# Another place and another shape of uneven column cuts in split-precision matmuls

**Trace summary.** How to read it: one execution, slowest core, us unless ns; L and a number is a source line. 1 busy time by engine, 2 the same in 40 slices (tenths; PEclk the granted TensorE clock), 3 DMA queues, 4 the chain that set the end, 5 groups by cost and what they waited for, 6 DMA issues and landing times. The chain is left out here.

```text
span 3600.8 us, 71968 instructions
## 1 busy us (share of the span) xinstructions
PE 3513.5 (98%) x27356; PEld 3343.2 (93%) x27356; DVE 1803.4 (50%) x2599; ACT 1540.2 (43%) x2207; POOL 203.1 (6%) x207
## 2 busy tenths in 40 slices
PE   8999899999999999979999999999999999999997
PEld 7888799999999989879899898998999999999997
DVE  5455553333333454365565565555655544545544
ACT  3455433333333333354454544544545434434433
POOL 1000000000000000040010010100101000100100
PEclk9999999999999999989999999999999999999999
DMA  5111323223332322256575565655655545554543
GB/s 192 36 51 39 135 94 99 93 94 122 96 98 94 123 94 84 94 195 210 185 237 193 192 230 186 232 195 194 228 192 198 188 156 180 190 167 154 184 160 124
DMA packets 158043, 540.81 MB, mean 150 GB/s; under 512 B 23480, under 2 KB 23520, under 8 KB 157920
## 3 DMA queue, kind: packets, MB, share of 16 engines
q1 hardware_dynamic: 129440, 467.72, 39.4%
q0 software_dynamic: 23872, 62.99, 5.0%
q10 hardware_dynamic: 4608, 8.39, 0.6%
HBM read 515.54 MB, written 45.48 MB: 156 GB/s over the span
## 5 line engine op out<-in xcount | busy, mean ns | idle before, releaser
L302 DVE TENSOR_TENSOR wl<-wraw,wh 128x1024 fp32r<-128x1024 f32 x884 | 1082.6, 1225 | 1309.2 <-ACT wh L298 1290.2
L298 ACT ACTIVATE wh<-wraw 128x1024 fp32r<-128x1024 f32 x884 | 934.5, 1058 | 1138.1 <-PE ps L316 1130.5
L316 PE MATMUL ps<-exh,wh 128*128 128x240 f32 (+3 forms) x3588 | 1017.9, 284 | 4.8 <-issue 4.8
L316 PE MATMUL ps<-exh,wl 128*128 128x240 f32 (+3 forms) x3584 | 1017.4, 284 | 3.4 <-issue 3.2
L316 PE MATMUL ps<-exl,wh 128*128 128x240 f32 (+3 forms) x3584 | 1017.5, 284 | 0.4 <-issue 0.4
L316 PE MATMUL ps<-xs,wh 128*128 128x256 f32 x5248 | 820.8, 279 | 2.4 <-DVE qAl L746 2.0
L316 PEld LDWEIGHTS ps<-xs,wh 128*128 128x128 f32 x5248 | 698.2, 189 | 12.5 <-issue 8.5
L316 PEld LDWEIGHTS ps<-exh,wh 128*128 128x128 f32 x3588 | 676.3, 189 | 5.7 <-issue 5.3
L316 PEld LDWEIGHTS ps<-exh,wl 128*128 128x128 f32 x3584 | 675.7, 189 | 3.8 <-issue 3.8
L316 PEld LDWEIGHTS ps<-exl,wh 128*128 128x128 f32 x3584 | 675.9, 189 | 1.7 <-issue 1.5
L316 PE MATMUL ps<-xs,wl 128*128 128x256 f32 x2624 | 513.8, 277 | 0.0
(11 more groups left out here) (318 smaller groups left out, 3511.2 us busy)
## 6 DMA issues: line engine op xcount, KB each, us to landing
wraw<-in_w_expert SPq DMA_DIRECT2D x676, 512.0 KB
wraw<-in_w_main SPq DMA_DIRECT2D x208, 512.0 KB
hT<-in_xT POOLq DMA_DIRECT2D x2, 2048.0 KB, 10.4
h_d<-hT POOLq DMA_DIRECT2D x2, 2048.0 KB, 10.0
hT<-h_d POOLq DMA_DIRECT2D x2, 2048.0 KB, 13.8
xrow_d<-rows ACTq DMA_DIRECT2D x16, 256.0 KB, 2.0
hrow_d<-rows ACTq DMA_DIRECT2D x16, 256.0 KB, 3.1
yraw<-y_d POOLq DMA_DIRECT2D x4, 768.0 KB, 7.8
```

Source lines behind the costliest of these rows:

```text
L298: act.activation(wh[:, j], wraw[:, j], ACT.Copy).then_inc(hi_done, 1)
L302: dve.tensor_tensor(wl[:, j], wraw[:, j], wh[:, j].bitcast(F32), ALU.subtract).then_inc(lo_done, 1)
L316: mm = pe.matmul(out[:, s], a, b[:, s], start=first and part == 0 and c == 0, stop=last and part == 2 and d == n)
```

**Timings so far.**

| | before |
|---|---|
| median of 3 runs | 3603.76 us (3602.58 to 3603.97) |
| the profiled execution's own time | 3602.58 us |
| its span | 3600.8 us |
| mean granted TensorE clock | 0.991 |
| PE busy (matmul) | 3513.5 us, 98% of the span, 27356 instructions |
| PEld busy (weight load) | 3343.2 us, 93%, 27356 instructions |
| DVE busy | 1803.4 us, 50% |
| ACT busy | 1540.2 us, 43% |

**Computes.**

```python
h = h + mixer_ab(rmsnorm(h, g1), w_in, rel_a, sinks, w_out, t5_bias)
h = h + dense_swiglu(rmsnorm(h, g2), wg, wu, wd)
...
h = h + mixer_c(rmsnorm(h, g1), w_in, vg, ws, bs, w_out)
h = h + moe_swiglu(rmsnorm(h, g2), wr, weg, weu, wed)
...
def dense_swiglu(h, w_gate, w_up, w_down):
    return (jax.nn.silu(h @ w_gate) * (h @ w_up)) @ w_down
```

**Patch.**

`product` loses the free list of cuts and gets a flag `narrow`: the first of its three passes is then cut into pieces of 128 columns (four for 512 columns, two for 240 or 256, three for 288 or 304). The places change too. In the dense stage only the first gate tile of each half, the first unit of each down projection and the unit behind the column sums have it; every expert item has it in its first gate tile, and the 288- and 304-wide items also in the first unit of both down projections. The output projection and the mixing keep their place.

```diff
--- before.py
+++ after.py
@@ -304,20 +304,17 @@
 
         COLS = 256
 
-        def product(pe, out, a_hi, a_lo, b_hi, b_lo, first, last, wide=False, cuts=None):
+        def product(pe, out, a_hi, a_lo, b_hi, b_lo, first, last, wide=False, narrow=False):
 
             n = b_hi.shape[-1]
             for part in range(3):
                 a, b = ((a_hi, b_hi), (a_hi, b_lo), (a_lo, b_hi))[part]
-                w = COLS if n == 2 * COLS and not wide else n
-                edges = [*cuts, n] if cuts and part == 0 else [*range(0, n, w), n]
-                for c, d in zip(edges[:-1], edges[1:]):
-                    s = slice(c, d)
+                w = P if narrow and part == 0 else COLS if n == 2 * COLS and not wide else n
+                for c in range(0, n, w):
+                    s = slice(c, min(c + w, n))
                     mm = pe.matmul(out[:, s], a, b[:, s], start=first and part == 0 and c == 0,
-                                   stop=last and part == 2 and d == n)
+                                   stop=last and part == 2 and c + w >= n)
             return mm
-
-        EVEN = (0, 320)
 
         def wtile(w, j, k):
             return w[:, j, k * P:(k + 1) * P]
@@ -949,13 +946,13 @@
 
         A0 = 4
 
-        def out_unit_pe(pe, q, j, half, b, ready=None, order=tuple(range(KD)), kick=False):
+        def out_unit_pe(pe, q, j, half, b, ready=None, order=tuple(range(KD)), narrow=False):
             pe.wait_ge(lo_done, 4 * q + j + 1)
             for i, k in enumerate(order):
                 if ready:
                     ready(i)
                 mm = product(pe, bank(b), wtile(wh, j, k), wtile(wl, j, k), xs[:, half, 0, k], xs[:, half, 1, k],
-                             i == 0, i == KD - 1, cuts=EVEN if kick and i == 0 else None)
+                             i == 0, i == KD - 1, narrow=narrow and i == 0)
             return mm
 
         def out_proj_pe(pe):
@@ -968,7 +965,7 @@
             for u in range(KD):
                 if u >= 4:
                     pe.wait_ge(op_add, A0 + 8 + u - 3)
-                out_unit_pe(pe, QO + 2 + u // 4, u % 4, 1, 4 + u % 4, kick=u == 1).then_inc(unit_used, 1)
+                out_unit_pe(pe, QO + 2 + u // 4, u % 4, 1, 4 + u % 4, narrow=u == 1).then_inc(unit_used, 1)
                 if u == 0:
                     sum_pe(pe, 0, 0)
 
@@ -1216,7 +1213,7 @@
 
 
 
-        def gate_up_pe(pe, q0, phi, nf, n, x, f0, ready, b=0, cuts=lambda u, r: None):
+        def gate_up_pe(pe, q0, phi, nf, n, x, f0, ready, b=0):
             def body(q, j, u):
                 par, up = (j - phi) % 4 // 2, (j - phi) % 2
                 pe.wait_ge(lo_done, 4 * q + j + 1)
@@ -1229,7 +1226,7 @@
                         ready(k)
                     mm = product(pe, bank(b + 2 * up + par, n), wtile(wh, j, k), wtile(wl, j, k),
                                  x[0][:, k, 0:n], x[1][:, k, 0:n], k == 0, k == KD - 1,
-                                 cuts=None if k else cuts(u, (j - phi) % 4))
+                                 narrow=isinstance(u, int) and u == 0 and not up and k == 0)
                 mm.then_inc(unit_used, 1)
             tiles(pe, q0, phi, nf, body, 1)
 
@@ -1274,20 +1271,19 @@
 
 
         def down_pe(pe, q0, phi, nf, n, a_hi, a_lo, b, acts=None, beside=None):
-            def body(q, j, u, first=False, last=False):
-                even = n == HALF and j in (phi, (phi + 1) % 4)
+            def body(q, j, u, first=False, last=False, narrow=False):
                 pe.wait_ge(lo_done, 4 * q + j + 1)
                 for ff in range(2):
                     rh, rl = (a[:, bass.ds(2 * u + ff, 1), 0:n].rearrange("p a t -> p (a t)") for a in (a_hi, a_lo))
                     for d in range(4):
                         c = slice(512 * ff + P * d, 512 * ff + P * d + P)
                         mm = product(pe, bank(b + d, n), wh[:, j, c], wl[:, j, c], rh, rl,
-                                     first and ff == 0, last and ff == 1, cuts=EVEN if even and ff == 0 and d == 0 else None)
+                                     first and ff == 0, last and ff == 1, narrow=narrow and ff == 0 and d == 0)
                 mm.then_inc(unit_used, 1)
             nu = nf // 2
             if acts is not None:
                 pe.wait_ge(act_lo, acts - 2)
-            body(q0, phi, 0, first=True)
+            body(q0, phi, 0, first=True, narrow=True)
             full = (nu - 2) // 4
             units(pe, q0 + (phi + 1) // 4, (phi + 1) % 4, 4 * full, body, first=1)
             if beside:
@@ -1296,7 +1292,7 @@
             for r in range(1 + 4 * full, nu):
                 if r == nu - 1 and acts is not None:
                     pe.wait_ge(act_lo, acts)
-                body(q0 + (phi + r) // 4, (phi + r) % 4, r, last=r == nu - 1)
+                body(q0 + (phi + r) // 4, (phi + r) % 4, r, last=r == nu - 1, narrow=beside is not None and r == 1 + 4 * full)
 
         def feed_act(act, q0, phi, n):
             units(act, q0 + 1, phi, n, lambda q, j, u: hi_part(act, q, j))
@@ -1327,7 +1323,7 @@
                 if half == 1:
                     pe.wait_ge(y_add, 4)
                 gate_up_pe(pe, *at(u0), NF_D, HALF, x_half(0), half * NF_D,
-                           lambda k: pe.wait_ge(d_lo, 8 * half + k + 1), b, lambda u, r: EVEN if r == 0 else None)
+                           lambda k: pe.wait_ge(d_lo, 8 * half + k + 1), b)
                 if half == 0:
                     pe.wait_ge(op_add, A0 + 2 * KD)
                 else:
@@ -1424,7 +1420,7 @@
                 else:
                     pe.wait_ge(v_gelu, 12 + 4 * u)
                 q, j = at(4 * Q_U + u)
-                out_unit_pe(pe, q, j, half, 4 * (u % 2) + half, kick=u == 0 and half == 0).then_inc((bank_full, unit_used)[half], 1)
+                out_unit_pe(pe, q, j, half, 4 * (u % 2) + half, narrow=u == 0 and half == 0).then_inc((bank_full, unit_used)[half], 1)
 
             def spatial(u):
                 b = 4 * (u % 2) + 2
@@ -1863,8 +1859,7 @@
         def item_pe(pe, it, n):
             q = it * TURNS_E + Q_MOE
             f0 = it * NF_E + F0
-            gate_up_pe(pe, q, 0, NF_E, n, (exh, exl), f0, lambda k: pe.wait_ge(x_lo, 8 * it + (k + 1)),
-                       cuts=lambda u, r: (0, 192) if n == 2 * P and isinstance(u, int) and r % 2 else None)
+            gate_up_pe(pe, q, 0, NF_E, n, (exh, exl), f0, lambda k: pe.wait_ge(x_lo, 8 * it + (k + 1)))
             pe.wait_ge(hg_ok, 6 * it + YS0)
             d0, d1 = down_e(0), down_e(1)
             if by_rows(n):
```

**Forecast.** The prediction took TensorE to bound the kernel wherever the change acts. Added pieces less removed cuts and quicker recovery, 4.6 - 2.8 - 0.5 = +1.3 us, gave likeliest 3605 us, range 3597 to 3619.

**Outcome.** Run time went up by 0.56%.

The changed kernel takes 3623.93 us (median of 5 runs, 3621.99 to 3627.16) against 3603.76 us: 20.2 us more, a ratio of 1.0056 (95% interval 1.0042 to 1.0069).

The account below looks back on a forecast made before the run.

Parts of the forecast that it names:

- The step that failed: Dense, mixing and 256-wide items: 128-column pieces also set the fast pace; the +1.3 us sum needs this.
- the products behind the spatial mixing: After the 128-column block of the spatial mixing, products step at 0.68 us, the fast value; called only a hint.
- The rival: Dense stages, 256-wide items: pieces don't set the pace; 40 us, one stage about 10 us; slower by over 0.2%: 0.27.
- a loop that is no longer cut anew: Dense stages and 256-wide items: the fast pace might be lost there, 4.4 ns on each matmul.
- The terms of the sum: Whole kernel: added pieces 4.6 us, cuts taken out 2.8 us, quicker recovery 0.5 us; together +1.3 us.
- 0.22 forecast: Ten dense, projection and mixing places: four 128-column matmuls in place of two cost 0.22 us each, 2.2 us together.
- The 0.11 us for each added piece of the 240-wide items: Expert items 240 and 256 wide: one extra matmul costs 0.11 us.
- the 0.2 us of the 288- and 304-wide ones: Expert items 288 and 304 wide, nine places: two extra matmuls cost at most 0.2 us.
- the hope on that side: 288-wide items, never cut before: the pieces might quicken them; no size given.
- The quicker recovery behind the column sums: Dense down projections, behind their column sums: a quicker recovery should give back 0.5 us.

**Why the prediction was wrong.**

The forecast was 3605 us, between 3597 and 3619, on the view that uneven cuts only move TensorE from its slow pace to its fast one, that pieces of 128 columns do this as well as a 320/192 cut, and that the rest is the price of the pieces. The kernel took 3623.93 us.

**The main cause.** In the dense stage, once the pace is slow, four pieces of 128 columns hardly ever turn it, and about one of the two halves runs slow. In the profile of the changed kernel 172 matmuls fall in 20 us there instead of 179, and half 1 takes 300.06 instead of 289.07 us up to its column sums; with the units before it, from the column sums of half 0 on, that makes about 13 us. Two altered kernels bear it out. The changed kernel with nothing but the shapes put back (320/192, and 192/64 in the 256-wide items) took 3609.3 us, 14.6 less, of which some 2 are the price of the pieces. The kernel before with nothing but its 320/192 cuts made into pieces of 128 took 3626.73 us, 22.8 more than before, although it kept all 48 places; some 9 of these are the price of the pieces, the rest a dense stage that was slow from 798 to 1177 us.

**The second cause, not foreseen.** The change moves the 256-wide items' cut from the second and fourth tile to the first, directly behind 512-column matmuls. The second such item is fast from its start when nothing is cut there (in seven profiles, those without any cut among them) and was slow in all four with a cut there, of either shape: 158.41 instead of 152.59 us. In the kernel with the shapes put back, moving this cut alone to the second tile, in both 256-wide items, brought 3609.3 down to 3602.61 us, level with before. These two moves together undo all of the loss. In the first 256-wide item the same place works the other way: uncut it began slow in seven profiles of seven, and with a cut in its first product, 192/64 or two pieces of 128, it was fast in four of four.

**The step that failed: that 128-column pieces set the fast pace.** It rested on the products behind the spatial mixing, which step at the fast value. But there the pace had been fast already, as the prediction itself said, and a block is 24 matmuls of 128 columns in a row. In the kernel without cuts such a block did turn a slow pace, at 1356 us (117.8 ns a matmul before it, 113.4 behind it); four pieces are another matter. Over all profiles, 4 x 128 met a settled slow pace at 24 places that could be read and turned it at one; 320/192 did so at 7 of 9, the two misses being one place of one program, seen twice. These places are not independent of each other, so this is a tendency and no law.

**The rival was priced, its odds were not.** "The pieces don't set the pace" stood there with 4.4 ns on each matmul and about 10 us for one stage. Both sizes hold: 117.8 - 113.3 = 4.5 ns, and 11.0 us for half 1. It was taken for the smaller chance. The trace of before had the warning: behind the column sums at 794 and 1155 us even its 320/192 cut left the pace slow, and the next cut, two units of work later, mended it. With only one or two tries in a stretch, a miss costs the stretch.

**What makes the pace slow.** The forecast feared a loop that is no longer cut anew. Loops keep the pace: 130 us and more at 179 matmuls in 20 us. It is the column sums, two 512-column float32 matmuls between two units, that upset it: in all profiles, where they stood between units of the output or down projections, a fast pace was slow behind them 20 times of 20, and a slow one fast 10 times of 13. A cut directly behind the sums has a part only in the second: a fast pace was lost 7 times of 7 without such a cut, and a slow one turned 8 times of 8 with it, of either shape, but 2 of 5 without. Before, the next 320/192 cut mended this within 12 us. In the changed kernel no later cut does, so the pace alternates from one column sum to the next, and in each of its two profiles one dense half was slow: half 1 in the first, half 0 (520 to 540 us: 172) in the second, at about the same price.

**The terms of the sum.** A product cut 4 x 128 in the fast pace took 0.92 us against 0.68, 0.24 more (0.22 forecast). The 0.11 us for each added piece of the 240-wide items and the 0.2 us of the 288- and 304-wide ones came out as said. The 288-wide items stayed at 152 matmuls in 20 us, so the hope on that side was void. The quicker recovery behind the column sums, put at 0.5 us, came once in the first profile (fast from 1168 us on, 71.59 us to the end of the dense stage against 71.85, so 0.3 us net) and not behind the sums at 793 us, where the pace stayed slow. Together: 13 us dense, 5.8 us second 256-wide item, 2.1 us pieces in the items of other widths, some 21 us; measured 20.2. The profiled execution took only 3617.46 us since its first expert item, where the granted clock is still recovering from the routing (0.81 from 1580 to 1600 us before, 0.93 after), was 5.8 us shorter than before; in a second profile of the same kernel it was 1.8 us longer, so this is none of the change's doing. In that second profile the 240-column matmuls of this item stepped at 113.3 ns instead of 112.0, at full clock, so they seem to have two paces as well.

That a piece of 128 columns is no cheaper than one of 256 (111 against 113 ns) fits a weight load with each piece. The Trainium skill ("TensorE: Matmul & The Clock Gate", section "LDWEIGHTS (loading the stationary operand)") gives a load P / 1.2 ns for P columns; an estimate from this is 106.7 ns for 128. The steps of 110 to 113 ns agree roughly; the trace draws a single load as 188 or 189 ns long, with starts 0.11 us apart. That the load is what limits these steps is argued, not shown.

**What stays open.** What the pace hangs on within a cut. One 320/192 cut alone, in the kernel without others, left a slow pace as it was, in both of its profiles, and four pieces of 128 at the same place turned it. The starts behind such cuts differ by a few ns only. That the two paces are two stable orders of weight loads and matmuls is an argument from these starts, not shown.

**What to carry to other kernels.**

Where a stream of equal matmuls has two paces, count matmuls per window stage by stage: busy time and granted clock look the same in both. A disturbance that only probably restores the good pace has to come again soon, and has to be one that does: pieces of 128 columns failed in every fourth tile, too. Weigh its price (0.05 us here) against a whole stage at the bad pace (11 us), and put it behind a settled stretch, not right behind the thing that upsets it. Take evidence that a remedy works from a place that was bad before it, not from one that was good already.

**What the runs showed that was not expected.**

- The same instructions at a full granted clock, with TensorE busy all the time, run at 117.8 or at 113.3 ns a matmul of 256 columns, for hundreds of us, and a pair of 512-column matmuls in between turned the fast one into the slow one 20 times of 20, and the slow one into the fast one 10 times of 13.
- Without any cut the kernel takes 3635.76 us, 32 us more than before: unevenly cutting 52 products of thousands is worth 0.9%.
- A cut can harm: directly behind 512-column matmuls it kept the second 256-wide item from the fast pace, 5.8 us, while in the same place of the first such item it brought the fast pace.
